# Scan, key and norm steps moved between the stages of a two-layer mixer, and experts grouped by size

**Profile.** One profiled execution on the slowest core, in us unless ns is written; L12 is line 12 of the kernel. 1 busy time (PEld: TensorE's weight loads), 2 busy tenths in 40 slices (PEclk: granted clock), 3 DMA queues, 4 the chain that ended last, 5 costly groups with the idle time before them and its releaser, 6 DMA issues.

```text
span 2045.1 us, 20265 instructions
## 1 busy us (share of the span) xinstructions
PE 1834.6 (90%) x8590; PEld 888.2 (43%) x8590; DVE 541.4 (26%) x1311; ACT 281.4 (14%) x655; POOL 25.6 (1%) x31
## 2 busy tenths in 40 slices
PE   5999699699999999998896878899987998969897
PEld 2454344444444554445455555343332443323433
DVE  3115556442232343001316454101100010010012
ACT  2121133212000000000221321001100011000100
POOL 0000100000000000000000000000000000000000
PEclk8999789698999999999898587999997999979999
DMA  9123331135645695533111015999999999999881
GB/s 349 62 72 114 123 118 48 36 102 207 225 165 190 198 331 186 172 106 101 54 49 55 1 41 209 391 358 373 392 390 393 375 366 390 389 393 388 295 310 43
DMA packets 227097, 437.61 MB, mean 214 GB/s; under 512 B 9640, under 2 KB 79656, under 8 KB 226856
## 3 DMA queue, kind: packets, MB, share of 16 engines
q1 hardware_dynamic: 226984, 435.99, 59.1%
HBM read 434.92 MB, written 1.05 MB: 213 GB/s over the span
## 4 chain that ended last, share of the span: by engine, by line
PE 82%; DVE 6%; SPq 4%; issue 3%; DMA 3%; ACT 1%; POOL 1%; POOLq 0%; DVEq 0%
PE bank L1027 15%; PE bank L928 14%; PE bank L497 10%; PE bank L1040 7%; PE bank L984 6%; PE bank L935 4%; SPq L1227 3%; PE bank L596 3%; PE bank L714 2%; PE bank L608 2%; PE bank L991 2%; PE bank L735 2%; DVE mem L1571 2%; DVE Y L1571 2%; DMA mem<-in_moe_w_down 2%
## 5 line engine op out<-in xcount | busy, mean ns | idle before, releaser
L928 PE MATMUL bank<-mem,X 128*64 128x512 f32 (+1 forms) x1536 | 331.2, 579 | 47.8 <-issue 44.0
L1027 PE MATMUL bank<-mem 128*128 128x512 f32 (+1 forms) x768 | 313.7, 562 | 1.5 <-ACT mem L1305 1.5
L1305 ACT ACTIVATE mem<-bank 128x256 f32<-128x256 f32 (+4 forms) x260 | 115.7, 454 | 781.5 <-PE bank L1027 320.0
L497 PE MATMUL bank<-mem 128*128 128x512 f32 (+1 forms) x512 | 208.8, 566 | 4.8 <-ACT mem L1305 4.8
L928 PEld LDWEIGHTS bank<-mem,X 128*64 128x64 f32 x1536 | 108.6, 141 | 235.5 <-issue 221.5
L1027 PEld LDWEIGHTS bank<-mem 128*128 128x128 f32 x768 | 144.4, 192 | 148.0 <-issue 143.0
L1571 DVE TENSOR_TENSOR GATE<-GATE,bank 128x256 f32<-128x256 f32 (+1 forms) x72 | 23.8, 359 | 552.2 <-ACT GATE L1305 552.2
L1040 PE MATMUL bank<-mem 128*128 128x512 f32 x352 | 158.9, 592 | 0.0
L984 PE MATMUL bank<-mem,GATE 128*64 128x512 f32 x640 | 144.6, 594 | 2.9 <-DMA mem<-in_moe_w_down 2.9
L497 PEld LDWEIGHTS bank<-mem 128*128 128x128 f32 x512 | 99.1, 196 | 105.7 <-issue 96.9
L1305 ACT ACTIVATE GATE<-bank 128x256 f32<-128x256 f32 (+2 forms) x120 | 41.2, 371 | 587.0 <-PE bank L928 422.6
(11 more groups left out here) (206 smaller groups left out, 1423.8 us busy)
## 6 DMA issues: line engine op xcount, KB each, us to landing
mem<-in_moe_w_gate SPq DMA_DIRECT2D x80, 1024.0 KB, 13.7
mem<-in_moe_w_up SPq DMA_DIRECT2D x80, 1024.0 KB, 14.2
mem<-in_moe_w_down SPq DMA_DIRECT2D x40, 2048.0 KB, 16.1
mem<-in_w_ada SPq DMA_DIRECT2D x24, 1024.0 KB, 5.1
mem<-in_w_ada SPq DMA_DIRECT2D x10, 2048.0 KB, 8.5
mem<-in_ffn_w_gate SPq DMA_DIRECT2D x20, 1024.0 KB, 5.3
mem<-in_ffn_w_up SPq DMA_DIRECT2D x20, 1024.0 KB, 7.9
mem<-in_ffn_w_down SPq DMA_DIRECT2D x20, 1024.0 KB, 9.8
```

What stands on the lines that cost most here:

```text
L497: last = mm(o, lhsT(k), rhs(k), start=(k == 0), stop=(k == KD - 1))
L928: last = mm(o[64 * h:64 * h + 64, 0:n], xe[:, k, 0:64], gu[:, k, :, n // 2 * h:n // 2 * h + n // 2], start=k == 0, stop=k == KD - 1)
L1027: last = mm(bank[4 + b][:, 0:2 * u], ht[:, k, (b0 + b) * P:(b0 + b) * P + P], gu[:, k, :, 0:u], k == 0, k == KD - 1)
L1305: return nc.scalar.activation(o, i, func, **kw)
```

**Timings so far.**

| quantity | value |
|---|---|
| median of 3 runs | 2047.35 us |
| profiled execution, its own time | 2046.99 us |
| its span | 2045.1 us |
| TensorE matmuls busy | 1834.6 us (90%) |
| VectorE busy | 541.4 us (26%) |
| ScalarE busy | 281.4 us (14%) |
| GpSimd busy | 25.6 us (1%) |
| mean transfer rate | 214 GB/s, 437.61 MB in all |

**Task.**

```python
def hybrid_mixer(hx, hc, rope_cos, rope_sin, lp, ctx_out):
    q_x, k_x, v_x, z_x, xbc_x, dt_x, hy_x = split_proj(hx @ lp['w_in'])
    q_c, k_c, v_c, z_c, xbc_c, dt_c, hy_c = split_proj(hc @ lp['w_in'])
    ...
    q_l = apply_axial_rope(rms_norm(_heads(q_x, ATT_HEADS), lp['q_norm']), rope_cos, rope_sin) * scale
    k_l = apply_axial_rope(rms_norm(_heads(k_x, ATT_KV_HEADS), lp['k_norm']), rope_cos, rope_sin)
    ...
    att_l = latent_window_attention(..., k_l, _heads(v_x, ATT_KV_HEADS), k_cx, v_cx, sink)
    ssd_l, ssd_c = ssd_bidirectional(ssd_prep(xbc_x, dt_x, lp), ssd_prep(xbc_c, dt_c, lp), ...)
    y_l = merge_groups(att_l, ssd_l, z_x, hyena_operator(hy_x, lp), lp)
    ...

def merge_groups(att, ssd_y, z, hy, lp):
    ssd_out = rms_norm(ssd_y.reshape(z.shape).astype(z.dtype) * jax.nn.silu(z), lp['ssd_norm'])
    y = jnp.concatenate([rms_norm(att, lp['att_out_norm']), ssd_out,
                         group_rms_norm(hy, lp['hy_out_norm'], HYENA_GROUPS)], axis=-1)
    return y @ lp['w_out']

# in ssd_chunked, for each block of 128 tokens and each direction
    decay = jnp.exp(jnp.where(lower, seg, -jnp.inf))
    scores = jnp.einsum('bclhn,bcshn->bclsh', cc, bc)
    y_diag = jnp.einsum('bclsh,bcshp->bclhp', scores * decay, xdt)
    y_off = jnp.einsum('bclhn,bchpn->bclhp', cc, jnp.moveaxis(h_start, 0, 1)) * jnp.exp(la)[..., None]

# moe_swiglu, layer 1
    for e in range(N_EXPERTS):
        out = out + combine[:, e:e + 1] * swiglu(t, wg[e], wu[e], wd[e])
```

**Change tried.** Four things are moved. The product of B and C of a block (`ssd_grams`) is split from `ssd_scores`, so that a block's decays are made while the block before it is finished. Queries and keys of block b are turned ahead of `ssd_mix` of block b, each with a root of its own. The norms of attention and hyena are asked at one unit of the loop and applied at the next, the hyena's in two parts. The experts go in turns of size: first all that take the same branch as expert 0, then the others; a table built on VectorE says which expert stands at each position, and SyncE and VectorE read it.

```diff
 
-            return (eng.value_load(table[0:1, 2 * e:2 * e + 1], min_val=0, max_val=1),
-                    eng.value_load(table[0:1, 2 * e + 1:2 * e + 2], min_val=0, max_val=1))
+            return [eng.value_load(table[0:1, NE * w + e:NE * w + e + 1], min_val=0, max_val=1) for w in range(2)]
+
+        def expert_at(eng, p):
+
+            return eng.value_load(table[0:1, 2 * NE + p:2 * NE + p + 1], min_val=0, max_val=NE - 1)
-        def experts(eng, job):
+            return eng.value_load(table[0:1, 3 * NE + 2 * i + 1:3 * NE + 2 * i + 2], min_val=0, max_val=NE - 1)
+
+        def experts(eng, job, at=None):
 
             now = sizes(eng, 0)
+            which = [0] * NE
             for e in range(NE):
                 then = sizes(eng, e + 1) if e + 1 < NE else None
+                if at is not None and e + 1 < NE:
+                    which[e + 1] = at(eng, e + 1)
                 if e == NE - 1:
                     eng.wait_ge(again_ready, 1)
                     again = any_turn(eng)
                 with eng.If(now[0]):
-                    job(e, 64)
+                    job(e, 64, *which[e:e + 2])
                 with eng.If(now[1]):
-                    job(e, ROWS)
+                    job(e, ROWS, *which[e:e + 2])
                 now = then
             return again
...
-        HY_NORM = [24, 17]
+        HY_NORM = [[23, 24], [16, 17]]
+
+        def att_norm_at(layer, b):
+
+            return min(8 * b + 10, 8 * len(blocks_out(layer)))
@@ -643,12 +657,13 @@
                     hy_product(layer, w, 0)
                     ssd_scores(layer, 0)
                     hy_product(layer, w, 1)
-                    ssd_outputs(layer, 0)
+                    ssd_grams(layer, 0)
                     ssd_scores(layer, 1)
                     hy_product(layer, w, 2)
                     tile_ends(S)
                     ada_products(0, LATE_TILES[0])
-                    ssd_outputs(layer, 1)
+                    ssd_outputs(layer, 0)
+                    ssd_grams(layer, 1)
                     ssd_scores(layer, 2)
                     w = tile(384)
                     hy_product(layer, w, 3)
@@ -656,15 +671,18 @@
                     tile_done.append(None)
                     ada_products(0, LATE_TILES[1])
                     ada_sums()
-                    ssd_outputs(layer, 2)
+                    ssd_outputs(layer, 1)
+                    ssd_grams(layer, 2)
                     ssd_scores(layer, 3)
                     hy_product(layer, w, 4)
                     ada_products(0, LATE_TILES[2])
                     ada_sums()
-                    ssd_outputs(layer, 3)
+                    ssd_outputs(layer, 2)
+                    ssd_grams(layer, 3)
                     hy_product(layer, w, 5)
                     tile_done[g_last] = (S.full, S.n)
                     ada_products(0, LATE_TILES[3])
+                    ssd_outputs(layer, 3)
                     ada_sums()
                     ada_sums()
@@ -679,9 +697,11 @@
                     ssd_scores(layer, 0)
                     w = tile(384)
                     hy_product(layer, w, 3)
+                    ssd_grams(layer, 0)
+                    ssd_scores(layer, 1)
                     hy_product(layer, w, 4)
                     ssd_outputs(layer, 0)
-                    ssd_scores(layer, 1)
+                    ssd_grams(layer, 1)
                     hy_product(layer, w, 5)
                     tile_ends(S)
                     ssd_outputs(layer, 1)
...
@@ -770,6 +790,8 @@
                                   dta[:, b, r * 4 + h:r * 4 + h + 1].broadcast_to([P, P]), con(tri))
                     V.close(last)
                     marks["seg", layer, b, r] = V.n
+
+            def ssd_grams(layer, b):
                 for g in range(2):
                     o = V.open()
                     V.close(mm(o[:, 0:P], xbcs[64 * g:64 * g + 64, 2, b * P:b * P + P],
...
@@ -849,7 +871,6 @@
                         filter_stage(layer + 1, STAGE_AFTER_PRODUCT[n[0]])
                     n[0] += 1
 
-                c.hear(y_ready)
                 turn_y(0)
                 turn_y(1)
@@ -1174,7 +1195,7 @@
                     if before:
                         sp.wait_ge(*tile_done[before[-1]])
                     if i == len(own) - 1:
-                        c.hear(y_ready)
+                        c.hear(y_ready, len(blocks_out(layer)))
                     sp.dma_start(tile_view(slot, n), src.rearrange("(k p) n -> p k n", p=P)
                                  ).then_inc(tile_in[slot], 16)
                     if i == (4 if layer == 0 else 0):
                     for e in range(NE):
-                        wg, wu, wd = [rows_of(w, e) for w in ("moe_w_gate", "moe_w_up", "moe_w_down")]
+                        if e == 1:
+                            sp.wait_ge(table_ready, 1)
+                        at = expert_at(sp, e) if e else 0
+                        wg, wu, wd = [rows_of(w, at) for w in ("moe_w_gate", "moe_w_up", "moe_w_down")]
                         for s in range(MSTEPS):
                             rows_loads(e, s, 0, wg, wu)
                             rows_loads(e, s, 1, wg, wu)
@@ -1286,13 +1310,18 @@
                 c.tell(nc.gpsimd.memset(hyp[:, :, :, SEQ + 1:SEQ + 2], 0.0), pads_ready)
                 h40 = mhalf[:, 0:40].rearrange("p (b h) -> p b h", b=NB)
                 rsqrt(srst[:, 0:NB], ssum[:, 0:NB], mhalf[:, 0:NB])
-                rsqrt(qrst[:, 0:nb, :], qsum[:, 0:nb, :], h40[:, 0:nb, :])
-                if nb < NB:
-                    rsqrt(qrst[:, nb:NB, 8:10], qsum[:, nb:NB, 8:10], h40[:, nb:NB, 8:10])
+                for b in range(NB):
+                    h0 = 0 if b < nb else HEADS
+                    rsqrt(qrst[:, b, h0:10], qsum[:, b, h0:10], h40[:, b, h0:10])
                 rsqrt(srst[:, 0:nb], ssum[:, 0:nb], mhalf[:, 0:nb])
                 h16 = mhalf[:, 0:16].rearrange("p (b h) -> p b h", b=NB)
-                rsqrt(grst[:, 0:nb, :], gs[:, 0:nb, :], h16[:, 0:nb, :])
-                rsqrt(srst[:, 0:nb], ssum[:, 0:nb], mhalf[:, 0:nb])
+                for i in range(8 * nb + 2):
+                    for b in range(nb):
+                        if i == att_norm_at(layer, b):
+                            rsqrt(srst[:, b:b + 1], ssum[:, b:b + 1], mhalf[:, 0:1])
+                    for t in range(2):
+                        if i == HY_NORM[layer][t]:
+                            rsqrt(grst[:, t:nb:2, :], gs[:, t:nb:2, :], h16[:, t:nb:2, :])
                 for b in range(nb):
                     rsqrt(srst[:, b:b + 1], ssum[:, b:b + 1], mhalf[:, 0:1])
 
@@ -1408,8 +1437,8 @@
                         hy(ch)
                     decays(0)
                     hy(3)
+                    decays(1)
                     hy(4)
-                    decays(1)
                     hy(5)
 
             def attention(layer):
...
@@ -1684,6 +1713,7 @@
                 src, sq = tokp[:, b, h0 * HD:10 * HD], junk_d[:, h0 * HD:640]
                 link(tt(sq, src, src, ALU.mult))
                 link(v.tensor_reduce(qsum[:, b, h0:10], sq.rearrange("p (h d) -> p h d", d=HD), AX_X, ALU.add))
+                mean_sq(qsum[:, b, h0:10], HD)
 
             def all_states(layer):
                 dve.wait_ge(a_free, marks["xsb", layer])
@@ -1700,6 +1730,7 @@
                     for r, nxt in to:
                         last = v.tensor_copy(hin[:, r, nxt, :], o[:, 256 * r:256 * r + 256])
                     V.give(last)
+                key_sums(layer, NB - 1)
                 c.done()
 
                 for i, (r, b) in enumerate(((0, 3), (0, 0), (1, 2), (1, 1))):
@@ -1766,17 +1799,10 @@
                     link(v.scalar_tensor_tensor(out=y, in0=y, scalar=srst[:, b:b + 1], in1=par("ssd_norm"),
                                                 op0=ALU.mult, op1=ALU.mult))
 
-            def key_rsqrt(layer):
-                nb = len(blocks_out(layer))
-                mean_sq(qsum[:, 0:nb, :], HD)
-                if nb < NB:
-                    mean_sq(qsum[:, nb:NB, 8:10], HD)
-                    ask_rsqrt()
+            def turn_keys(layer, b):
+
+                h0 = heads_of(layer, b)
                 ask_rsqrt()
@@ -1807,19 +1833,23 @@
                 time_steps(layer)
                 dve.wait_ge(const_in, 16)
                 all_states(layer)
+                last = blocks_out(layer)[-1]
+                ssd_decays(layer, 0)
                 for b in blocks_out(layer):
+                    turn_keys(layer, b)
                     ssd_mix(layer, b)
-                    if b >= 2:
-                        ada_sums(0, LATE_TILES[b - 2])
+                    if b < last:
+                        ssd_decays(layer, b + 1)
+                    if layer == 0 and 1 <= b <= 2:
+                        ada_sums(0, LATE_TILES[b - 1])
                     ssd_sums(layer, b)
                 if layer == 0:
                     ada_sums(0, LATE_TILES[2])
                     ada_sums(0, LATE_TILES[3])
```

(80 more changed lines are left out.)

**Effect.** New time over old: 0.9747, so faster.

The changed kernel takes 1993.51 us (median of 4 runs, 1992.26 to 2000.95) against 2046.35 us before: 52.8 us less, a ratio of 0.9747 with a 95% interval of 0.972 to 0.9775. The forecast was 2014 us, with a range down to 1999.

The account below looks back on a forecast made before the run. Each of three places was taken as bound by something else, the experts by TensorE until about 1710 us, then by transfers. The terms 13 + 9 + 2.4 + 7 + 3 - 2 = 32 us off 2047 gave 2014 us, likely 1999 to 2030.

Parts of the forecast that it names:

- the order of the experts: Expert stage: the four wide experts first, then those with few rows; forecast to give nothing.
- The trade: Experts, wide first: TensorE sets the pace until about 1710 us, transfers then need 312, tail 22; 2044, as now.
- the mixers and the table: All terms together, both layers and the longer table: 13 + 9 + 2.4 + 7 + 3 - 2 = 32 us off.
- Scan and key steps under the projections: Between projections and attention: key steps moved under the projections take 13 us off in layer 0, 7 in layer 1.
- The term for layer 0: Gap of 25.4 us before the first transposed key: VectorE, with about 53 us after its states, ends 13 us earlier.
- a term of 9 us: Layer 0 attention loop: norm in two parts, root asked one unit ahead, takes about 9 of a 13.1 us stop.
- Behind the loop: After the attention loop: three norm multiplications give 2.4 us in layer 0; 3 us are taken in layer 1.
- The table: Ahead of the first expert: the longer table holds it up by about 2 us.

**Why the forecast was right in direction and wrong in size.**

**The main cause of the gain, missed: the order of the experts.** The prediction said that the new order puts the experts with the code branch for 96 rows (wide) first and those for 64 (few-row) behind, and gives nothing. It misread the ranks in the diff, as did the description of the change ahead of it. The order alternates wide and few-row experts, and that is worth 36.1 us of the 52.8: with the old order put back alone the kernel took 2029.64 us against 1993.51. The mechanism is balance within the buffer. The weights of one expert are 3 x 1024 x 2816 numbers of 4 bytes, 34.6 MB, so at about 390 GB/s they need 89 us. TensorE needs about 102 us for a wide expert and 67, with the gap behind it 78, for one with few rows; a pair of one each takes 180 to 182 us against 177 for its weights. The three slots of weights hold only half an expert, so the transfers can repay one short expert with one long one, not two in a row. In the old order (wide, few, few, wide, few, few, wide, wide) each second few-row expert ran dry and took 95 us, with 24.9 us of TensorE waits for weights in all; in the alternating order there are none, and the expert stage went from 762.0 to 726.1 us. The waits are most of that and not all: the two experts that ran dry also kept TensorE busy for 72.3 and 71.2 us at a granted clock of 0.92 and 0.93, where the other few-row experts took 67.2 at 1.00, and TensorE's busy time up to the put back fell by 9 us. With the down weights loaded for the first expert alone, the old order took 1992.17 us, with no wait for weights: without the bytes there is nothing to balance.

The Trainium skill, "Perfetto Trace Analysis", section "Roofline", holds that a core whose partner is idle can pull more than its 358 GB/s share of memory bandwidth and is bounded by its 16 DMA engines at about 435 GB/s together. This program runs on one core, and the trace agrees: 390 to 394 GB/s at a DMA share of 1.04 to 1.05, above the share and below the bound, which no run here reached.

**The trade was costed for the wrong order, and a little too kindly.** The prediction put the expert stage with all wide experts first level with before, which made 2014 us in sum. With the four wide experts first and all else as changed, the kernel took 2036.35 us, 22 us above. Its expert stage came to 767.6 us against 762.0 before, so 5.6 of them are there: from the first few-row expert to the last weights took 317.6 us where 312 had been estimated. The rest is in the mixers and the table: up to the first expert that kernel was 16.1 us ahead of the one before, where 32 had been forecast.

**Scan and key steps under the projections: right mechanism, smaller size in layer 0.** The prediction took 13 us off in layer 0 and 7 in layer 1 for key steps that no longer stand in a gap of TensorE ahead of the attention loop; the first key is transposed 8.7 us earlier in layer 0, and layer 1 gains 8.6. The term for layer 0 assumed that VectorE would work without a pause from its states on. It does not: the two engines hand work to and fro. VectorE stands idle for 10.0 and 9.6 us, until TensorE's modulation sums (L561) end near 209 and 230 us. TensorE in turn waits at the products for a block's decays (L789), which come right behind the B and C products of the block before; VectorE turns queries and keys before it takes those up (total us, times, longest us, the stretch 180 to 249 us):

```profile
PE bank L789 <- DVE mem L1600: 10.7, 2, 6.8
...
PE bank L789 <- DVE Y L1600: 1.8, 2, 0.9
```

So TensorE's gap ahead of the first key fell by 21 us, from 25.4 to 4.4, but it waits 12.5 us inside the projections, where the old kernel waited 2.8.

**Norms in the attention loop: a term of 9 us that was hardly there.** The prediction took 9 us off because the root of the long convolution's (hyena's) norm would be asked one unit of the loop ahead. The stop of the loop in layer 0 stayed at 13 us (366.54 to 379.67 before, 358.46 to 371.67 after). VectorE has 16 norm operations of 0.43 us to do there either way, and two waits of 1.2 us for GpSimd took the place of one of 3.0. With the norm put back in one piece the way from the first key of layer 0 to the first parameter transfer behind the loop took 143.8 us against 142.6, and the whole kernel 1997.12 us against 1993.51, not the 9 us more that the term asks for. Behind the loop, three scalings fewer and a shorter root cut the way from TensorE's last product to the first parameter transfer from 6.5 to 3.7 us, where 2.4 had been expected. In layer 1 3 us were expected behind the loop, and the way from the first key to the first transpose behind it shrank by 0.8, from 85.6 to 84.8.

**The table.** The longer table that VectorE sorts was forecast to hold up the first expert by 2 us, and the way there grew by 4.1. Its last entry that the order needs is written 7.6 us after VectorE has built the first gather (1246.72 plus 0.48, to 1254.77); in the kernel before it was 2.4 us. The chain's gap ahead of the first expert grew from 5.24 to 9.60 us. From the table to the first expert it is 10.3 us before and 9.7 after, so the reads of the table and the jump used to hide in part behind the gather, and now follow the table.

In sum the mixers and the table gave 18.7 us where 32 were forecast, and the order gave 35.9 where nothing was. With the order read rightly, the same sum would have come to 2014 less 36, 1978 us, and been 16 too low. So it is luck that the forecast missed by no more than 20 us: 13 us too much for the mixers and the table stood against 36 that it did not see.

**What to carry to other kernels.**

Where a stream of transfers feeds jobs of unequal compute, compare the mean of neighbouring jobs that fit in the buffer with the transfer time, not the total; interleave long and short jobs so that the buffer depth covers each run of short ones. A request and its wait are only as far apart as the work of the engine that waits, so moving a wait by one step of a loop hides nothing if that engine is the late one. Read an index computation with a small example before costing what it orders.

**What the runs showed of the hardware.**

A jump over the code of the other branch is a visible cost. Going from a few-row expert to a wide one skips two blocks of code and takes 10.5 to 11.3 us of TensorE's time, skipping one takes 3.6 to 7.2, and from a wide to a few-row expert, with none to skip, it is 0.5 us or nothing. These gaps depend on the transfers beside them: with a third of the weight bytes left out the longer ones fell from 10.5 and 10.9 us at 394 GB/s to 8.0 and 7.9 at 186, and the total, with the gap ahead of the first expert, from 48.7 to 38.3 us. The rate alone does not set them: with the wide experts first, gaps between two wide experts took 6.5 to 7.2 us at 262 to 282 GB/s, and those between two few-row ones 3.6 and 4.6 at 386 to 387.

The Trainium skill, "Runtime: NRT & Kernel Launch", section "Instruction fetch mechanics", says that a taken branch whose target is outside the window already fetched forces a DMA fetch of the target page before execution goes on. The gaps agree with that: they come where code is skipped, and the longest shrink when other DMA traffic does. TensorE reads its two entries of the table for every position alike, and where no code is skipped 0.5 us at most is left. But no run here moved the code itself, so a stall on code is argued and not shown.

A stop of TensorE costs more than its own length. In the kernel before, 32 products took 7.09 us behind a gap of 0.5 us and 9.56 behind one of 4.4, and eight products took 3.68 us behind a wait of 9.1 and 1.9 without one; over the whole expert the mean granted clock was 0.92 against 1.00.
